# Attention's probability-value products with one stationary tile of 128 query columns in place of two of 64

**Profile.** One profiled execution on the slowest core, in us unless ns is written; L12 is line 12 of the kernel. 1 busy time (PEld: TensorE's weight loads), 2 busy tenths in 40 slices (PEclk: granted clock), 3 DMA queues, 4 the chain that ended last, 5 costly groups with the idle time before them and its releaser, 6 DMA issues.

```text
span 2774.4 us, 46936 instructions
## 1 busy us (share of the span) xinstructions
PE 2707.8 (98%) x16720; PEld 2318.8 (84%) x16720; DVE 2002.8 (72%) x2633; ACT 1613.8 (58%) x2313; POOL 364.4 (13%) x311
## 2 busy tenths in 40 slices
PE   8999999999899999999999999999998999999998
PEld 8998888888788888887899988888886888888877
DVE  4138884676589999999541488755856999999985
ACT  4323345353588888888442333453535888888875
POOL 1021000034101111111010300000431111111110
PEclk9999999999999999999999999999999999999999
DMA  6112133265699999999330221222747999999981
GB/s 199 39 49 76 54 86 88 61 215 186 219 351 391 392 392 391 392 390 345 121 101 26 65 73 54 82 80 80 225 163 249 366 392 393 392 392 392 392 318 54
DMA packets 277045, 605.20 MB, mean 218 GB/s; under 512 B 20093, under 2 KB 140957, under 8 KB 276769
## 3 DMA queue, kind: packets, MB, share of 16 engines
q1 hardware_dynamic: 264928, 564.01, 55.7%
q0 software_dynamic: 11968, 39.15, 5.6%
HBM read 546.45 MB, written 56.62 MB: 217 GB/s over the span
## 4 chain that ended last, share of the span: by engine, by line
PE 78%; issue 13%; DVE 6%; DVEq 1%; ACT 1%; DMA 1%; POOLq 0%; POOL 0%; SPq 0%; ACTq 0%
PE PS L2097 20%; PE PS L2099 20%; PE PS L2098 20%; PE PS L2126 12%; PE PS L2077 1%; DVE flo L1446 1%; PE PS L2554 1%; PE PS L2545 1%; DVE rA L1573 1%; PE PS L2387 1%; DVE s L1563 1%; PE PS L2341 0%; PE PS L2255 0%; DMA xe<-h_rows,idxT 0%; PE PS L2306 0%
## 5 line engine op out<-in xcount | busy, mean ns | idle before, releaser
L1441 DVE TENSOR_TENSOR wlo<-raw,whi 128x1024 fp32r<-128x1024 f32 (+2 forms) x872 | 1031.3, 1218 | 339.2 <-ACT whi L911 316.8
L911 ACT ACTIVATE whi<-raw 128x1024 fp32r<-128x1024 f32 (+2 forms) x872 | 897.4, 1047 | 360.1 <-PE PS L2099 347.1
L2126 PE MATMUL PS<-hT,fhi 128*128 128x512 f32 (+1 forms) x2048 | 452.0, 343 | 3.0 <-DVE flo L1446 1.3
L2097 PE MATMUL PS<-whi,xeT 128*128 128x512 f32 x1024 | 401.8, 392 | 2.8 <-DVE xeT L1451 2.8
L2098 PE MATMUL PS<-wlo,xeT 128*128 128x512 f32 x1024 | 400.8, 391 | 0.0
L2099 PE MATMUL PS<-whi,xeT 128*128 128x512 f32 x1024 | 400.4, 391 | 0.0
L2097 PE MATMUL PS<-whi,hT 128*128 128x432 f32 (+1 forms) x960 | 361.6, 377 | 1.7 <-DVE hT L1451 1.4
L2099 PE MATMUL PS<-whi,hT 128*128 128x432 f32 (+1 forms) x960 | 356.8, 372 | 0.0
L2098 PE MATMUL PS<-wlo,hT 128*128 128x432 f32 (+1 forms) x960 | 356.7, 372 | 0.0
L2126 PEld LDWEIGHTS PS<-hT,fhi 128*128 128x128 f32 x2048 | 316.9, 189 | 47.5 <-issue 3.5
L2126 PE MATMUL PS<-hT,flo 128*128 128x512 f32 (+1 forms) x1024 | 264.9, 340 | 0.0
(11 more groups left out here) (321 smaller groups left out, 3582.6 us busy)
## 6 DMA issues: line engine op xcount, KB each, us to landing
raw<-in_w_gate_e SPq DMA_DIRECT2D x256, 512.0 KB, 9.4
raw<-in_w_up_e SPq DMA_DIRECT2D x256, 512.0 KB, 8.2
raw<-in_w_down_e SPq DMA_DIRECT2D x256, 512.0 KB, 8.0
raw<-in_w_in SPq DMA_DIRECT2D x64, 512.0 KB, 4.4
raw<-in_w_in SPq DMA_DIRECT2D x48, 432.0 KB, 4.4
gate_logits<-raw SPq DMA_DIRECT2D x32, 384.0 KB, 2.7
gate_logits<-fout SPq DMA_DIRECT2D x32, 384.0 KB, 2.7
gates<-gate_logits SPq DMA_DIRECT2D x32, 384.0 KB, 5.1
```

The lines of the kernel that those rows point to most:

```text
L911: A(whi[slot % SPLIT][:, 0:w], raw[slot][:, 0:w], ACT.Copy).then_inc(s_hi, 1)
L1441: V.tensor_tensor(wlo[j % SPLIT][:, 0:w], raw[j % slots][:, 0:w], whi[j % SPLIT][:, 0:w].bitcast(F32), ALU.subtract).then_inc(s_lo, 1)
L2097: nc.tensor.matmul(out, x[0], w[0], start=first, stop=False)
L2126: m = nc.tensor.matmul(PS[:, bb, 0:(t1 - t0) * 128], w[wn], x[xn](t0, t1), start=first and p == 0, stop=last and p == 2)
```

**Old kernel.**

| what | before |
|---|---|
| median of 3 runs (lowest to highest) | 2774.63 us (2773.74 to 2775.2) |
| profiled execution, its span | 2776.47 us, 2774.4 us |
| TensorE multiplies, busy | 2707.8 us (98%), 16720 |
| TensorE weight loads, busy | 2318.8 us (84%), 16720 |
| VectorE, busy | 2002.8 us (72%) |
| ScalarE, busy | 1613.8 us (58%) |
| granted TensorE clock, mean | 0.991 |
| 265 to 285 us (attention, layer 1): TensorE, VectorE busy | 19.14, 18.72 of 20 us |
| 305 to 325 us: TensorE, VectorE busy | 17.39, 16.75 of 20 us |

**Task.**

```python
# A (global), q in blocks of 128 tokens, head dimension 64, 4 query heads on 2 key/value heads
s = jnp.einsum('bqkgd,bskd->bkgqs', qblk, k).astype(F32) * scale
p = jax.nn.softmax(s, axis=-1).astype(v.dtype)
return jnp.einsum('bkgqs,bskd->bqkgd', p, v)
...
# C (window): band() gives each query block the key block before it, its own and the next
e = jnp.exp(s - m)
p = e / (jnp.sum(e, axis=-1, keepdims=True) + jnp.exp(sk - m))
o = jnp.einsum('bnkgqs,bnskd->bnqkgd', p.astype(v.dtype), vb)
```

**Patch.** The inner loop over the two halves of the query columns goes. One product takes all 128 columns of a block of transposed probabilities as its stationary tile and writes 128 partitions of PSUM; the moving operand, 64 columns of values, is the same.

```diff
                         for k in range(nk):
-                            for r in (0, 64):
-                                mm = nc.tensor.matmul(PS[r:r + 64, 4 + (m // 4) % 2, h * HD:(h + 1) * HD],
-                                                      pt_blocks(m, nk)[:, k, r:r + 64],
-                                                      u[:, k0 + k, v0:v0 + HD], start=k == 0, stop=k == nk - 1)
+                            mm = nc.tensor.matmul(PS[:, 4 + (m // 4) % 2, h * HD:(h + 1) * HD], pt_blocks(m, nk)[:, k, :],
+                                                  u[:, k0 + k, v0:v0 + HD], start=k == 0, stop=k == nk - 1)
                         mm.then_inc(s_pv, 1)
```

**Forecast.** TensorE was taken as nearly the bound in both layers' attention stages: 23 us of added work, less waits of some 3 us and pauses of perhaps 1 us per layer, leaves 15 us, so 2789 us, range 2773 to 2801.

**Effect.** The edit hardly moved the run time (+0.39%).

The kernel with one stationary tile of 128 columns took 2785.26 us (median of 6 runs, 2782.59 to 2786.53), beside 2774.18 us for the kernel before (6 runs, 2772.93 to 2775.25). The ratio is 1.0039, with a 95% interval of 1.0027 to 1.0051: 11.1 us slower, about 7.5 to 14.1. The profiled execution after has a span of 2783.5 us.

What follows compares the result with a forecast made beforehand.

Steps and rivals of the forecast that it cites:

- The pace after: Attention products: 128-column load sets the pace; 64 more columns cost 52 ns, a whole load about 104 ns, against 55 ns stream.
- The pace before: Attention products: two column halves run side by side, 31 ns a pair, 61 ns per 128-column piece of work.
- The added work: TensorE in both layers' attention: 544 x 104 = 56.6 us in place of 1,088 x 31 = 33.7 us, 23 us more.
- What comes off: Attention stage: waits absorb some 3 us per layer, pauses between whole and halved array perhaps 1 us per layer.
- The way to the other side: Attention products: load hides behind previous multiply, pairs take 55 to 60 ns, about 2772 us; chances 0.10 faster, 0.24 within 0.2%.

**Why the prediction was right.**

The prediction was 2789 us, 15 us slower; measured were 2785.26 us, 11.1 us slower. Below, a pair is one load of stationary columns with the multiply behind it, and a group is the pairs of one tile of 128 tokens, its four heads together. The main cause is the one that the prediction named: **loading the 128 stationary columns of a float32 product takes about 108 ns, these loads follow one another, and the stream of 64 columns hides behind them.** By estimate that stream takes 58 ns, an eighth of the 0.46 us of a float32 multiply of 512 columns; the prediction put it at 55 ns. Two halves of 64 columns load and multiply side by side instead, so that the same work starts every 61 ns.

- *The pace after, 104 ns a pair, from the difference of two load records.* Measured 108 ns (16 pairs in 1.73 us). That the difference of two records of pipelined work gives a pace was assumed, and here it came out. The stream doesn't set the pace: with the streamed columns halved the pair still took 106 ns and the kernel 2786.9 us. The load does: with the same number of pairs and the same stream but loads of 64 columns (one half of the query columns left out) the pair took 61 ns and the kernel 2773.54 us, beside 2773.86 us for the kernel before on the same chip. That kernel also keeps the array divided; that the price goes with the columns loaded, and not with the undivided array as such, is argued from the load records (192 ns for 128 columns, 138 ns for 64) and not shown. The Trainium skill, page "TensorE: Matmul & The Clock Gate", section "LDWEIGHTS (loading the stationary operand)", puts a load at the number of columns over 1.2 in ns, by estimate 107 ns for 128. The products of this trace agree, with 106 to 108 ns; its transposes do not, as told below.
- *The pace before, two halves side by side at 31 ns a pair.* Shown: one half alone takes 2.01 us for a group whose two halves together took 2.02 us. The Trainium skill, page "TensorEngine Tiling (Array Packing)", section Key Properties, says that different tiles can load and multiply in parallel; those two numbers agree.
- *The added work, 23 us.* Where no wait disturbed them, groups went from 2.02 to 3.52 us (four key blocks; four such groups per layer) and from 1.08 to 1.73 us (two; six per layer). Two groups of three blocks went to 2.62 us, from about 1.6 (an estimate, one and a half times 1.08). Together 11.9 us per layer, 23.8 us in all: sized rightly.
- *What comes off, 8 us.* This was the term that was too small. As the traces have them, with their waits, the groups grew by 8.3 and 8.0 us in the two layers, so 23.8 - 16.3 = 7.5 us were given back inside the groups: slower products arrive later at copies that they had waited for. The prediction allowed about 6 us. One group shows it: it had paused 0.86 us for VectorE, took 3.09 us in all, and takes 3.54 us without a pause. The attention stage as a whole grew by 8.2 and 2.6 us, 10.8 us in all and close to the 11.1 us between the medians, so that another 5.5 us were given back between the groups; the prediction had 2 us, for pauses at the change from whole to halved array. Those read 0.11 us on the way in (from a score multiply to the first product 0.22 us before, 0.11 us after) and about 0.05 us on the way out (two transposes and on took 0.19 us before, from 311.20 to 311.39 us, and 0.14 us after, from 317.29 to 317.43 us), which over 24 groups is some 3.8 us, an estimate. No run took the pauses away by themselves, and the other 1.7 us are not accounted for. The spans of the two profiled executions differ by 9.1 us and not 10.8, because the one after was 1.7 us shorter outside the attention stages.
- *The way to the other side, about 2772 us, if the load hides behind the multiply before it.* It was the right rival, since it turns only on whether load or stream is longer. In these products the load is longer.

The main cause has a limit, which the kernel before shows. Transposes of the experts' stage load 128 float32 columns too and stream 96 (a row of the timeline, as start us, length us and count; then least, median and most ns of one):

```profile
787.32 0.82 PE L2554 MATMUL PS<-cst,sil 96*128 96x96 f32 x8
...
L2554 PEld LDWEIGHTS PS<-cst,sil x256: 137/141/144, 787.1 to 2666.6; 96*128 96x128 f32 x128
L2554 PE MATMUL PS<-cst,sil x256: 243/246/247, 787.3 to 2666.7; 96*128 96x96 f32 x128
```

The eight starts spread over 0.82 us less one multiply of 0.246 us, which is 82 ns from one to the next, and their load records last 141 ns and not 192. So in a transpose a load of 128 columns needs no more than 82 ns. Why a product's load takes longer, no run shows.

The growth of the stage looks uneven, 8.2 us in the first layer and 2.6 us in the second. This is not the change's mechanism, as the groups grew alike. During or shortly after waits of 1.6 to 2.3 us on VectorE or ScalarE, TensorE in the profiled executions sometimes ran a few microseconds at the lower clock (1.2 of 2.4 GHz). What that costs can be read from the same multiplies of the gate projection at both levels, here in the kernel before:

```profile
321.98 1.48 PE L2126 MATMUL PS<-hT,fhi 128*128 128x512 f32 x4
323.26 0.70 PE L2126 MATMUL PS<-hT,flo 128*128 128x512 f32 x2
...
325.09 0.86 PE L2126 MATMUL PS<-hT,fhi 128*128 128x512 f32 x4
325.79 0.53 PE L2126 MATMUL PS<-hT,flo 128*128 128x512 f32 x2
```

Four of them took 1.28 us from start to start at the lower clock and 0.70 us at the full one. The two profiles drew these stretches in different places. Slices of 20 us in the attention stage where the granted clock was clearly below 1, kernel after:

```profile
255.00:275.00 20.00, 17.75 (x109) 15.61 (x108) 16.02 (x21) 7.60 (x15) 0.00 (x0) 0.91 0.16 47
...
315.00:335.00 20.00, 18.36 (x110) 16.72 (x109) 15.33 (x30) 6.22 (x18) 0.00 (x0) 0.83 0.16 48
```

The columns are the stretch, its length, busy time and instructions of TensorE, its loads, VectorE, ScalarE and GpSimd, then the granted clock, the busy share of the DMA engines and the GB/s that they moved. Both slices lie in the first layer; in the second the clock stayed at 1.00. Before, it was one such slice in the first layer (0.91) and two in the second (0.91 each). A slice at 0.91 lacks by estimate 0.09 x 20 = 1.8 us, so the sums are nearly the same, 5.2 us after and 5.4 before. With them taken off, the stage grew by 4.8 us in the first layer and 6.2 us in the second.

**What to carry to other kernels.**

Count what a product loads against what it streams: with 64 or 32 streamed columns against 128 stationary ones, the float32 loads set TensorE's pace here (108 and 106 ns a pair, against an estimated 58 ns or less of stream), and fewer, larger instructions were slower. Two stationary halves side by side brought that price down to 61 ns, because the second half's work ran beside the first's (2.02 us for a group of both halves, 2.01 us for one alone). Don't take a load's time over from another kind of instruction: the transposes of this kernel load as many columns in at most 82 ns. And price a change on a busy engine with the waits in the rows around it: of some 24 us of added work 11 us reached the end.

**What the runs showed that was not expected.**

With all products of one half of the columns ahead of those of the other, I expected 55 to 62 ns a pair and measured 41 ns (64 pairs in 2.62 us). The trace shows multiplies of the next head on the free half starting at 270.02, 270.12 and 270.18 us, among the last three of the head before on the other half, which precede them in the program. So the halves need not alternate strictly to overlap; this order cost about 30% of the group's time (2.62 us in place of 2.02), and the kernel's median moved by a factor of 1.0008 (0.9998 to 1.0017), probably by so little because its attention stages met less of the lower clock than those of the kernel before: none in the profiled execution, against three slices of 20 us at 0.91 of the full clock.
